# The seven products of an FFN pair in three PSUM banks instead of one bank for each product

## The chip, the cores and the metric

One core of a Trainium2 chip runs the whole program. The metric is the device time of one execution in microseconds; the kernel before was run three times and takes 2764.28 us in the median (2762.7 to 2765.19).

## The reference

One inference step of a two-layer network over 640 tokens (512 of a sample, 128 of a prompt) with 1024 channels. Each layer is an FFN half-step, a mixer (a Fourier group beside an attention) and a second FFN half-step. The change touches the FFN alone:

```python
def _swiglu(h, wg, wu, wd):
    return (jax.nn.silu(h @ wg) * (h @ wu)) @ wd
...
h = _rmsnorm(x, p["norm_ffn1"]) * (1 + sc1) + sh1
x = x + 0.5 * g1 * _swiglu(h, p["w_ffn1_gate"], p["w_ffn1_up"], p["w_ffn1_down"])
```

with D_MODEL = 1024 and D_FF = 2816. There are four such FFN steps (two in each of two layers).

## The kernel before, in words

The 2816 hidden channels of an FFN are 22 tiles of 128; gate and up of one tile are a *pair*. So there are 22 pairs in each of the four steps, 88 in all. The two projections of a pair are not computed as four half-size block products (two halves of the tokens, two halves of the 1024 input channels for gate and up) but by seven, in the manner of Strassen and Winograd. The kernel names them P1 to P7. With the partial sums U2 = P1 + P6 and U3 = U2 + P7 the four results are

- gate, second half of the tokens (c11) = P1 + P2
- gate, first half (c12) = U2 + P5 + P3
- up, first half (c22) = U3 + P5
- up, second half (c21) = U3 + P4

A product is 4 steps of 128 input channels, and each step is three matmuls, since weights and activations are split in a high and a low part (high by high, low by high, high by low): 12 matmuls of 320 or 322 columns. The two extra columns carry the shift of the modulation. `product` (L649) issues the three matmuls, `up_product` (L770) a whole product.

TensorE's order in `cycle` (L806) for pair g is P2, P6, P5, P7, then P1 of pair g+1, then P4 and P3. The first pair of a step starts with P1, P2 and P3 mixed (`first_products`). In some chunks matmuls that make modulation vectors (`mods`, L706) stand between P1 and P4: two loads of 8 matmuls in each of the chunk's pairs 0 to 3, and at its pair 4 two transposes (`mod_turn`). The list MADE says which chunks do so: 0, 1 and 2 of steps 0 and 2 and chunk 0 of step 1.

The 22 pairs of a step are cut in four chunks of 5 or 6 (SIZES). After a chunk's pairs its *down* tiles follow: 8 output tiles of 128 channels over the chunk's hidden channels (`down_tiles`), in the PSUM pairs `pair(j)`. `chunk_of` says of a pair which chunk it is in and whether it is the first or the last of it.

Each product has its own PSUM bank: `up_bank` (L182) deals the banks 0 to 5 in turn, and a product that takes a bank again waits until the earlier product in it was read. Banks 6 and 7 serve the norm and the modulation.

Around the products, for each pair, with the lines of the profile:

- SP loads the raw weights of the pair (`pair_load`, after lo_22 of the pair two before), and behind the last pair of a chunk the first down tiles (`down_load`).
- POOL makes the sums of weight blocks that the scheme needs, three instructions (`weight_sums`, L624, L628, L631), into `sums_raw`. It starts when VectorE has read the sums of the pair before (lo_s, lo_34).
- ScalarE rounds weights to the high part: hi_11 (L1190), hi_12 (L1195), hi_22 (L1204), hi_s (L1216, after L628), hi_34 (L1226), and hi_down (L1237) for the down tiles. It also copies P1 out of its bank (`copy_a1`, L1316), applies silu (L1321), the up bias (L1327) and rounds the result (`a_part`, L1333).
- VectorE makes the low parts (lo_11, lo_12, lo_22, lo_s, lo_34, lo_down, and a_lo in `a_rest`: all L1706) and puts the results together: c11 (L1859), u2 (L1864), u2_p5 (L1870), u3 (L1875), c22 (L1880), c21 (L1884), the scaling by the norm of up (L1890) and of gate (L1900), c12 (L1895) and the product of both (`gated`, L1905).

Each engine works its queue in the order in which it is written, so an instruction that waits holds up everything behind it. VectorE's order in a pair that is neither first nor last: c12, gate scaling (of the pair before), lo_11 of the next, lo_34, gated (before), c11, u2, lo_12 (next), u2_p5, a_rest (before), u3, c22, lo_s (next), c21, up scaling, lo_22 (next). ScalarE's: hi_11 (next), hi_34, silu (before), hi_12 (next), a_part (before), hi_s (next), copy_a1 (next), hi_22 (next), up bias.

Of the kernel before, what the change touches and what calls it, by code (L numbers as in the profile page):

```python
# [34 lines left out]
KT = D // P  # L35
# [4 lines left out]
HALF = T // 2  # L40
# [137 lines left out]
NAMES = {n: of for of, n in DONE.items()}  # L178
UP_BANKS = 6


def up_bank(pair, name):  # L182

    f, t = divmod(pair, PAIRS)
    first = f * PAIRS + FIRSTS[f][chunk_of(pair)[0]]
    return (DONE[pair, name] - DONE[first, "P1"]) % UP_BANKS

# [53 lines left out]
def build(nc, i, o):  # L241
    ctx = ExitStack()
    with ctx:  # L243
# [112 lines left out]
        p1_copy, u_sum, p5_sum = lat_std[:, 0:TB - HALF], sq[:, 0:TB - HALF], std[:, 0:HALF]  # L356
        even32, odd32 = ta, tb
# [40 lines left out]
        s_a1, s_u2, s_u25, s_u3 = sem("p1_copied"), sem("sum_p1_p6"), sem("sum_p1_p6_p5"), sem("sum_p1_p6_p7")  # L398
# [245 lines left out]
        def _(pe):  # L644
# [4 lines left out]
            def product(outs, whi, wlo, xhi, xlo, first, last):  # L649

                for n, (out, v) in enumerate(zip(outs, xhi)):
                    nc.tensor.matmul(out, whi, v, start=first, stop=False)  # L652
                for out, v in zip(outs, xlo):
                    nc.tensor.matmul(out, whi, v, start=False, stop=False)  # L654
                for out, v in zip(outs, xhi):
                    mm = nc.tensor.matmul(out, wlo, v, start=False, stop=last)  # L656
                return mm
# [112 lines left out]
            def up_product(g, name, cols, weights, xhi, xlo, before=None):  # L770

                b, n = up_bank(g, name), DONE[g, name]
                first = g - g % PAIRS + FIRSTS[g // PAIRS][chunk_of(g)[0]]
                if n - DONE[first, "P1"] >= UP_BANKS:
                    held, which = NAMES[n - UP_BANKS]
                    pe.wait_ge({"P1": s_a1, "P2": s_c11, "P6": s_u2, "P5": s_c22, "P7": s_u3, "P4": s_c21,
                                "P3": s_c12}[which], held + 1)
                for i, (whi, wlo) in enumerate(weights):
                    if before:
                        before(i)  # L780
                    mm = product([bank(b, 0, cols)], whi, wlo, [xhi[i]], [xlo[i]], i == 0, i == KT // 2 - 1)
                mm.then_inc(s_product, 1)
# [10 lines left out]
            def ffn_step(l, f, nn):  # L793
# [5 lines left out]
                def p1(g):  # L799
                    pe.wait_ge(s_lo11, g + 1)  # L800
                    c, first, _ = chunk_of(g)
                    if first:
                        pe.wait_ge(s_xupd, xupd0 + KT * c - 1)
                    up_product(g, "P1", ext, unit(0), second_half(h_hi, 0), second_half(h_lo, 0))

                def cycle(g, following, c, n):  # L806
                    start = g == g0

                    def p3():
                        pe.wait_ge(s_lo34, g + 1)  # L810
                        up_product(g, "P3", HALF, unit(5), first_half(h_hi, 1), first_half(h_lo, 1))
# [3 lines left out]
                    else:  # L815
                        pe.wait_ge(s_lo12, g + 1)
                        up_product(g, "P2", ext, unit(1), second_half(h_hi, 1), second_half(h_lo, 1))
# [3 lines left out]
                               (lambda i: pe.wait_ge(s_tlo, step * KT // 2 + i + 1)) if start else None)  # L821
                    up_product(g, "P5", HALF, unit(3), differences(t_hi, 0, HALF), differences(t_lo, 0, HALF))
                    if start:
                        norm_columns(nn)
                    pe.wait_ge(s_lo34, g + 1)
                    up_product(g, "P7", HALF, unit(6), first_half(h_hi, 0), first_half(h_lo, 0))
# [6 lines left out]
                    pe.wait_ge(s_lo22, g + 1)  # L833
                    up_product(g, "P4", ext, unit(2), differences(t_hi, TB, TW), differences(t_lo, TB, TW))
# [14 lines left out]
                def down_tiles(c):  # L849
# [3 lines left out]
                    def part(j, ks):  # L853
                        out = halves(pair((j + 1) % 3))
# [308 lines left out]
        def _(act):  # L1163
# [148 lines left out]
            def copy_a1(g):  # L1312
                act.wait_ge(s_product, DONE[g, "P1"])
                act.wait_ge(s_u2, g)
                act.wait_ge(s_tlo, (g // PAIRS + 1) * KT // 2)
                nc.scalar.activation(p1_copy, bank(up_bank(g, "P1"), 0, TB - HALF), ACT.Copy).then_inc(s_a1, 1)  # L1316
# [7 lines left out]
            def up_bias(g):  # L1324
                act.wait_ge(s_usc, g + 1)
                for n, (v,) in groups(ub[:, 0:T]):
# [8 lines left out]
            def ffn_step(l, f, nn):  # L1335
# [3 lines left out]
                def cycle(g, c, n):  # L1339
# [11 lines left out]
                    if not first:  # L1351
                        a_part(g - 1)
                    if last:
                        hi_down(step, c, 0)
                    elif g == g0:
# [4 lines left out]
                    else:  # L1360
                        hi_s(g + 1)
                        copy_a1(g + 1)
# [306 lines left out]
        def _(dve):  # L1669
# [185 lines left out]
            def c11(g):  # L1855
                dve.wait_ge(s_product, DONE[g, "P2"])
                dve.wait_ge(s_a1, g + 1)
                dve.wait_ge(s_prod, g)
                tt(ga[:, HALF:TB], bank(up_bank(g, "P2"), 0, TB - HALF), p1_copy, ALU.add).then_inc(s_c11, 1)  # L1859

            def u2(g):
                dve.wait_ge(s_product, DONE[g, "P6"])
                dve.wait_ge(s_c21, g)
                tt(u_sum, bank(up_bank(g, "P6"), 0, TB - HALF), p1_copy, ALU.add).then_inc(s_u2, 1)  # L1864

            def u2_p5(g):
                dve.wait_ge(s_product, DONE[g, "P5"])
                dve.wait_ge(s_u2, g + 1)
                dve.wait_ge(s_c12, g)
                tt(p5_sum, bank(up_bank(g, "P5"), 0, HALF), u_sum[:, 0:HALF], ALU.add).then_inc(s_u25, 1)  # L1870

            def u3(g):
                dve.wait_ge(s_product, DONE[g, "P7"])
                dve.wait_ge(s_u25, g + 1)
                tt(u_sum[:, 0:HALF], bank(up_bank(g, "P7"), 0, HALF), u_sum[:, 0:HALF], ALU.add).then_inc(s_u3, 1)  # L1875

            def c22(g):
                dve.wait_ge(s_u3, g + 1)
# [475 lines left out]
```

## Time and profile before

| | |
|---|---|
| median of 3 runs | 2764.28 us |
| span of the profiled execution | 2759.8 us |
| TensorE busy | 2689.4 us, 97% |
| VectorE busy | 2017.3 us, 73% |
| ScalarE busy | 1216.1 us, 44% |
| POOL busy | 622.6 us, 23% |

The span runs from the first to the last instruction; the device time of a run is some 4.5 us more. Busy shares are averages over the whole program, in which the mixers and the down tiles load the engines differently from the FFN pairs. Matmuls are pipelined: one lasts 0.31 us by its row, while the next starts 0.15 us after it, so the pace is read from starts.

### The profile page before, as it was taken

How to read it: one execution, taken by the hardware profiler on the slowest of the kernel's cores; microseconds unless marked ns; L12 is line 12 of the kernel's file. 1: busy time of each engine (PE TensorE's matmuls, PEld its weight loads, DVE VectorE, ACT ScalarE, POOL GpSimd, SP SyncE). 2: the span in 40 equal slices, each digit the busy share in tenths (PEclk: the TensorE clock that was granted, in tenths of full speed). 3: DMA queues.
4: the chain of work that ended last, by engine and by line, in shares of the span. 5: the costliest groups of instructions: out<-in, count | busy, mean ns of one | idle time of the engine just before them, and what ended most of it. 6: DMA issues, size and time to landing. Idle time of an engine off the chain costs nothing. (4 is left out here: it accounts for less than half of the span.)

```text
span 2759.8 us, 44748 instructions
## 1 busy us (share of the span) xinstructions
PE 2689.4 (97%) x17878; PEld 2536.0 (92%) x17878; DVE 2017.3 (73%) x2736; ACT 1216.1 (44%) x1998; POOL 622.6 (23%) x323
## 2 busy tenths in 40 slices
PE   6999999999999999999999999999999999999997
PEld 3999999977799999999989999999778999999997
DVE  6878878766534788887888879787664358776876
ACT  5533435556422543343564335355563236443433
POOL 1322422022100124232321413210220002242230
PEclk9999999999999999999999999999999999999999
DMA  6445432210121253423224444322101222212312
GB/s 239 152 147 161 146 123 68 72 56 26 43 84 63 92 168 116 130 99 109 93 101 152 139 159 145 102 75 67 46 27 64 74 65 85 92 63 84 105 49 77
DMA packets 86446, 273.02 MB, mean 99 GB/s; under 512 B 8736, under 2 KB 10016, under 8 KB 86112
## 3 DMA queue, kind: packets, MB, share of 16 engines
q1 hardware_dynamic: 84800, 265.60, 29.1%
q10 hardware_dynamic: 1440, 4.56, 0.5%
q8 instruction: 143, 2.34, 0.4%
q14 instruction: 63, 0.52, 0.1%
HBM read 267.21 MB, written 2.92 MB: 98 GB/s over the span
## 5 line engine op out<-in xcount | busy, mean ns | idle before, releaser
L624 POOL TENSOR_TENSOR sums_raw<-raw_pairs 128x1024 f32<-128x1024 f32 x88 | 238.3, 2708 | 1627.9 <-DVE weights_lo L1706 1050.2
L652 PE MATMUL ps<-h_hi,weights_hi 128*128 128x322 f32 (+1 forms) x1408 | 440.3, 313 | 8.6 <-DVE t_lo L1706 3.1
L656 PE MATMUL ps<-h_hi,weights_lo 128*128 128x322 f32 (+1 forms) x1408 | 437.4, 311 | 0.0
L654 PE MATMUL ps<-h_lo,weights_hi 128*128 128x322 f32 (+1 forms) x1408 | 436.8, 310 | 0.0
L1706 DVE TENSOR_TENSOR weights_lo<-sums_raw,weights_hi 128x1024 fp32r<-128x1024 f32 (+2 forms) x296 | 329.7, 1114 | 56.5 <-ACT weights_hi L1237 26.7
L652 PE MATMUL ps<-t_hi,weights_hi 128*128 128x322 f32 (+1 forms) x1056 | 332.2, 315 | 5.3 <-DVE h_lo L1706 5.3
L652 PE MATMUL ps<-a_hi,weights_hi 128*128 128x320 f32 x1408 | 325.1, 312 | 3.3 <-DVE tmp L1884 2.5
L656 PE MATMUL ps<-t_hi,weights_lo 128*128 128x322 f32 (+1 forms) x1056 | 327.5, 310 | 0.0
L654 PE MATMUL ps<-t_lo,weights_hi 128*128 128x322 f32 (+1 forms) x1056 | 326.4, 309 | 0.0
L654 PE MATMUL ps<-a_lo,weights_hi 128*128 128x320 f32 x1408 | 321.5, 309 | 0.0
L656 PE MATMUL ps<-a_hi,weights_lo 128*128 128x320 f32 x1408 | 321.5, 309 | 0.0
L652 PEld LDWEIGHTS ps<-h_hi,weights_hi 128*128 128x128 f32 x1408 | 265.9, 189 | 16.6 <-issue 10.6
L1706 DVE TENSOR_TENSOR weights_lo<-raw_pairs,weights_hi 128x512 fp32r<-128x512 f32 x264 | 266.7, 1013 | 14.5 <-ACT weights_hi L1190 14.5
L656 PEld LDWEIGHTS ps<-h_hi,weights_lo 128*128 128x128 f32 x1408 | 266.3, 189 | 0.0
L654 PEld LDWEIGHTS ps<-h_lo,weights_hi 128*128 128x128 f32 x1408 | 266.3, 189 | 0.0
L652 PEld LDWEIGHTS ps<-a_hi,weights_hi 128*128 128x128 f32 x1408 | 234.2, 188 | 15.9 <-issue 11.9
L654 PEld LDWEIGHTS ps<-a_lo,weights_hi 128*128 128x128 f32 x1408 | 235.9, 188 | 0.0
L656 PEld LDWEIGHTS ps<-a_hi,weights_lo 128*128 128x128 f32 x1408 | 235.7, 188 | 0.0
L1678 DVE TENSOR_TENSOR mix_w_lo<-raw,mix_w_hi 128x1024 fp32r<-128x1024 f32 (+3 forms) x92 | 132.8, 1443 | 137.1 <-ACT mix_w_hi L1171 135.0
L652 PEld LDWEIGHTS ps<-t_hi,weights_hi 128*128 128x128 f32 x1056 | 198.6, 188 | 17.0 <-issue 10.3
L1216 ACT ACTIVATE weights_hi<-sums_raw 128x1024 fp32r<-128x1024 f32 x88 | 93.3, 1060 | 273.6 <-POOL sums_raw L628 152.8
L1237 ACT ACTIVATE weights_hi<-sums_raw 128x640 fp32r<-128x640 f32 (+1 forms) x120 | 94.4, 786 | 243.2 <-PE ps L656 213.1
(273 smaller groups left out, 5680.6 us busy)
## 6 DMA issues: line engine op xcount, KB each, us to landing
raw_pairs<-in_w_up SPq DMA_DIRECT2D x87, 1024.0 KB, 4.9
wm<-in_w_mod SPq DMA_DIRECT2D x88, 512.0 KB, 3.9
raw<-in_w_merge SPq DMA_DIRECT2D x32, 704.0 KB, 4.0
sums_raw<-in_w_down SPq DMA_DIRECT2D x56, 384.0 KB, 3.2
wm<-in_w_mod SPq DMA_DIRECT2D x80, 256.0 KB, 3.0
sums_raw<-in_w_down SPq DMA_DIRECT2D x64, 320.0 KB, 3.0
raw<-in_w_in SPq DMA_DIRECT2D x16, 512.0 KB, 3.6
raw<-in_w_out SPq DMA_DIRECT2D x16, 512.0 KB, 3.5
```

The costliest lines, as they stand in the source:

```text
L624: nc.gpsimd.tensor_tensor(sums_raw[:, UNIT:3 * UNIT].rearrange("p (s c) -> p s c", s=2), w.rearrange("p (s c) -> p s c", s=2)[:, :, 0:UNIT ...
L652: nc.tensor.matmul(out, whi, v, start=first, stop=False)
L654: nc.tensor.matmul(out, whi, v, start=False, stop=False)
L656: mm = nc.tensor.matmul(out, wlo, v, start=False, stop=last)
L1216: nc.scalar.activation(weights_hi[:, 3 * UNIT:5 * UNIT], sums_raw[:, 2 * UNIT:4 * UNIT], ACT.Copy).then_inc(s_his, 1)
L1237: nc.scalar.activation(weights_hi[:, w:w + n * P], down_raw(step, c, j), ACT.Copy).then_inc(s_dhi, 1)
L1678: tt(w_lo[s][:, 0:w], raw[s][:, 0:w], w_hi[s][:, 0:w].bitcast(F32), ALU.subtract).then_inc(s_split, 1)
L1706: return tt(out, whole, hi.bitcast(F32), ALU.subtract)
```

## The change

A pair is *lone* if it is the first of its chunk; all others are *joint*. Lone pairs keep separate banks and sums, at fixed bank numbers (P4 takes P6's bank, P7 takes P1's). A joint pair uses three banks, alternating with the next joint pair's three:

- P2 is accumulated onto P1 in P1's bank, which gives c11 there.
- ScalarE copies P1 from that bank into a second bank before P2 starts. P6 is accumulated there, which gives U2; ScalarE copies 320 columns of it to SBUF (`copy_u2`). Then P7 is accumulated onto it, which gives U3, again copied by ScalarE (`copy_u3`). Then P4, which gives c21.
- P5 goes to a third bank. c22 is that bank plus the copy of U3. Then P3 is accumulated onto P5, and c12 is the bank plus the copy of U2.

VectorE thus has no u2, u2_p5 and u3 in joint pairs; c11 and c21 multiply their bank by the norm while reading it, and the two scalings after that cover only the first half (320 columns). VectorE's c22, scaling and c21 come after lo_s of the next pair. The down tiles take the PSUM pairs in another turn, and their first tile waits for c11 instead of c22 and c21.

The diff, cut to its core:

```diff
+FIRST_BANKS = {"P1": 0, "P2": 5, "P3": 3, "P4": 4, "P5": 2, "P6": 4, "P7": 0}
+def lone(pair):
+    return chunk_of(pair)[1]
 def up_bank(pair, name):
+    if lone(pair):
+        return FIRST_BANKS[name]
+    f = pair // PAIRS
+    other = (pair % PAIRS - FIRSTS[f][chunk_of(pair)[0]]) % 2
+    return {"P1": 0, "P2": 0, "P5": 2, "P3": 2, "P6": 4, "P7": 4, "P4": 4}[name] + other
...
@@ TensorE, cycle @@
                         pe.wait_ge(s_lo12, g + 1)
+                        if not lone(g):
+                            pe.wait_ge(s_a1, g + 1)
                         up_product(g, "P2", ...)
...
+                    else:
+                        pe.wait_ge(s_u2c, joint_count(g))
                     up_product(g, "P7", ...)
                     if following:
                         p1(g + 1)
...
+                    else:
+                        pe.wait_ge(s_u3c, joint_count(g))
                     up_product(g, "P4", ...)
...
                         pe.wait_ge(s_lo34, g + 1)
+                        if not lone(g):
+                            pe.wait_ge(s_c22, g + 1)
                         up_product(g, "P3", ...)
@@ TensorE, down_tiles @@
-                        out = halves(pair((j + 1) % 3))
+                        out = halves(pair(j % 3))
                             if j == 0:
-                                pe.wait_ge(s_c22, last + 1)
-                                pe.wait_ge(s_c21, last + 1)
+                                pe.wait_ge(s_c11, last + 1)
@@ ScalarE @@
+            def copy_u2(g):
+                act.wait_ge(s_product, DONE[g, "P6"])
+                act.wait_ge(s_c12, g)
+                nc.scalar.activation(u2_copy, bank(up_bank(g, "P6"), 0, HALF), ACT.Copy).then_inc(s_u2c, 1)
+            def copy_u3(g):
+                act.wait_ge(s_product, DONE[g, "P7"])
+                act.wait_ge(s_c22, g)
+                nc.scalar.activation(u3_copy, bank(up_bank(g, "P7"), 0, HALF), ACT.Copy).then_inc(s_u3c, 1)
@@ ScalarE, cycle @@
                     if not first:
+                        copy_u2(g)
                         a_part(g - 1)
                     if last:
                         hi_down(step, c, 0)
+                        copy_u3(g)
...
                     else:
                         hi_s(g + 1)
+                        if not first:
+                            copy_u3(g)
                         copy_a1(g + 1)
@@ VectorE, cycle @@
                     c11(g)
-                    u2(g)
+                    if first:
+                        u2(g)
                     if following:
                         lo_12(g + 1)
-                    u2_p5(g)
+                    if first:
+                        u2_p5(g)
...
-                    if not first:
+                    if first:
+                        u3(g)
+                        c22(g)
+                    else:
                         a_rest(g - 1)
-                    u3(g)
-                    c22(g)
                     if last:
                         lo_down(step, c, 0)
                     else:
                         lo_s(g + 1)
-                    c21(g)
-                    up_scaled(g)
+                    if first:
+                        c21(g)
+                        up_scaled(g)
+                    else:
+                        c22(g)
+                        up_scaled(g)
+                        c21(g)
```

## Rows read from the trace of the kernel before

**Rows 1.** The page, its head and its part 1: busy time of each engine

```profile
span 2759.8 us, 44748 instructions
...
PE 2689.4 (97%) x17878; PEld 2536.0 (92%) x17878; DVE 2017.3 (73%) x2736; ACT 1216.1 (44%) x1998; POOL 622.6 (23%) x323
```

**Rows 2.** Waits of TensorE: who waited for whom, us, times, longest

```profile
PE ps L706 <- DMA wm_start<-in_w_mod: 18.9, 13, 14.2
...
PE ps L652 <- DVE weights_lo L1706: 3.0, 3, 1.3
...
PE ps L652 <- DVE tmp L1884: 2.5, 2, 2.2
```

**Rows 3.** Timeline of TensorE: start, duration; P2, P7's end, P4, P3, P2

```profile
1294.59 0.31 PE L652 MATMUL ps<-h_hi,weights_hi 128*128 128x322 f32 x1
...
1301.53 0.31 PE L656 MATMUL ps<-h_hi,weights_lo 128*128 128x320 f32 x1
...
1303.45 0.31 PE L652 MATMUL ps<-t_hi,weights_hi 128*128 128x322 f32 x1
...
1305.21 0.30 PE L652 MATMUL ps<-h_hi,weights_hi 128*128 128x320 f32 x1
...
1306.98 0.31 PE L652 MATMUL ps<-h_hi,weights_hi 128*128 128x322 f32 x1
```

**Rows 4.** Timelines of VectorE, POOL and ScalarE beside the same pair

```profile
1295.09 0.48 DVE L1895 TENSOR_TENSOR tmp<-ps,tmp 128x320 f32<-128x320 f32 x1
1295.68 0.83 DVE L1900 TENSOR_TENSOR tmp<-tmp,r_one 128x642 f32<-128x642 f32 x1
1296.42 0.69 DVE L1706 TENSOR_TENSOR weights_lo<-raw_pairs,weights_hi 128x512 fp32r<-128x512 f32 x1
1297.02 1.22 DVE L1706 TENSOR_TENSOR weights_lo<-sums_raw,weights_hi 128x1024 fp32r<-128x1024 f32 x1
...
1299.92 1.87 DVE L1706 TENSOR_TENSOR weights_lo<-raw_pairs,weights_hi 128x512 fp32r<-128x512 f32 x1
...
1304.47 1.39 DVE L1706 TENSOR_TENSOR weights_lo<-sums_raw,weights_hi 128x1024 fp32r<-128x1024 f32 x1
...
1298.41 2.83 POOL L624 TENSOR_TENSOR sums_raw<-raw_pairs 128x1024 f32<-128x1024 f32 x1 [10.46 <-DVE weights_lo L1706]
1301.32 1.62 POOL L628 TENSOR_TENSOR sums_raw<-sums_raw,raw_pairs 128x512 f32<-128x512 f32 x1
...
1302.97 1.06 ACT L1216 ACTIVATE weights_hi<-sums_raw 128x1024 fp32r<-128x1024 f32 x1 [3.21 <-POOL sums_raw L628]
1303.94 0.42 ACT L1316 ACTIVATE tmp<-ps 128x322 f32<-128x322 f32 x1
```

**Rows 5.** Timeline of TensorE in a chunk that makes modulation vectors: before P4

```profile
305.89 1.07 PE L706 MATMUL ps<-wm,cond 128*32 128x256 f32 x16
306.89 0.41 PE L652 MATMUL ps<-t_hi,weights_hi 128*128 128x322 f32 x1
```

**Rows 6.** Timelines of TensorE and ScalarE: a last pair's P2, its hi_down

```profile
1121.78 0.31 PE L652 MATMUL ps<-h_hi,weights_hi 128*128 128x322 f32 x1
...
1129.42 0.85 ACT L1237 ACTIVATE weights_hi<-sums_raw 128x768 fp32r<-128x768 f32 x1 [1.17 <-DMA sums_raw<-in_w_down]
```

**Rows 7.** Timelines of VectorE and POOL at 934 us, ahead of the second step

```profile
934.19 0.49 DVE L1709 SCALAR_TENSOR_TENSOR tmp<-tmp 128x320 f32<-128x320 f32 x1
934.60 2.69 DVE L1726 TENSOR_TENSOR tmp<-tmp 128x320 f32<-128x320 f32 x1
...
934.39 2.54 POOL L624 TENSOR_TENSOR sums_raw<-raw_pairs 128x1024 f32<-128x1024 f32 x1 [223.06 <-DVE mix_w_lo L1678]
```

**Rows 8.** Timelines of ScalarE and TensorE, step 0's second pair: hi_12, P7's start

```profile
70.55 0.62 ACT L1195 ACTIVATE weights_hi<-raw_pairs 128x512 fp32r<-128x512 f32 x1
...
70.71 0.31 PE L652 MATMUL ps<-h_hi,weights_hi 128*128 128x320 f32 x1
```

**Rows 9.** Busy time in a stretch of down tiles: each engine, (instructions)

```profile
1360.00:1395.00 35.00, 35.00 (x237) 35.00 (x237) 27.48 (x54) 21.69 (x39) 0.00 (x0) 0.99 0.24 72
```

More of the change, by code:

```diff
@@ L647, in _, with product @@
                 pe.sem_inc(started, START)
-            def product(outs, whi, wlo, xhi, xlo, first, last):
+            def product(outs, whi, wlo, xhi, xlo, first, last, onto=False):
                 for n, (out, v) in enumerate(zip(outs, xhi)):
-                    nc.tensor.matmul(out, whi, v, start=first, stop=False)
+                    nc.tensor.matmul(out, whi, v, start=first and not onto, stop=False, skip_group_check=onto)
                 for out, v in zip(outs, xlo):
-                    nc.tensor.matmul(out, whi, v, start=False, stop=False)
+                    nc.tensor.matmul(out, whi, v, start=False, stop=False, skip_group_check=onto)
                 for out, v in zip(outs, xhi):
-                    mm = nc.tensor.matmul(out, wlo, v, start=False, stop=last)
+                    mm = nc.tensor.matmul(out, wlo, v, start=False, stop=last, skip_group_check=onto)
                 return mm
@@ L770, in up_product @@
             def up_product(g, name, cols, weights, xhi, xlo, before=None):
[L772 to L777, printed above, removed]
+                b, onto = up_bank(g, name), not lone(g) and name not in ("P1", "P5")
                 for i, (whi, wlo) in enumerate(weights):
@@ L780, in up_product @@
                         before(i)
-                    mm = product([bank(b, 0, cols)], whi, wlo, [xhi[i]], [xlo[i]], i == 0, i == KT // 2 - 1)
+                    mm = product([bank(b, 0, cols)], whi, wlo, [xhi[i]], [xlo[i]], i == 0, i == KT // 2 - 1, onto)
                 mm.then_inc(s_product, 1)
@@ L803, in p1 @@
                         pe.wait_ge(s_xupd, xupd0 + KT * c - 1)
+                    elif not lone(g - 1):
+                        if lone(g - 2):
+                            pe.wait_ge(s_usum, lone_count(g - 2) * 3)
+                        else:
+                            pe.wait_ge(s_c11, g - 1)
                     up_product(g, "P1", ext, unit(0), second_half(h_hi, 0), second_half(h_lo, 0))
@@ L1856, in c11 @@
                 dve.wait_ge(s_product, DONE[g, "P2"])
-                dve.wait_ge(s_a1, g + 1)
                 dve.wait_ge(s_prod, g)
-                tt(ga[:, HALF:TB], bank(up_bank(g, "P2"), 0, TB - HALF), p1_copy, ALU.add).then_inc(s_c11, 1)
+                if lone(g):
+                    dve.wait_ge(s_a1, g + 1)
+                    ins = tt(ga[:, HALF:TB], bank(up_bank(g, "P2"), 0, TB - HALF), p1_copy, ALU.add)
+                else:
+                    ins = tt(ga[:, HALF:TB], bank(up_bank(g, "P2"), 0, TB - HALF), r_one[:, HALF:TB], ALU.mult)
+                ins.then_inc(s_c11, 1)
             def u2(g):
@@ L1882, in c21 @@
+                tt(ub[:, 0:HALF], bank(up_bank(g, "P5"), 0, HALF), whole, ALU.add).then_inc(s_c22, 1)
             def c21(g):
                 dve.wait_ge(s_product, DONE[g, "P4"])
-                tt(ub[:, HALF:TB], bank(up_bank(g, "P4"), 0, TB - HALF), u_sum, ALU.add).then_inc(s_c21, 1)
+                if lone(g):
+                    ins = tt(ub[:, HALF:TB], bank(up_bank(g, "P4"), 0, TB - HALF), u_sum, ALU.add)
+                else:
+                    ins = tt(ub[:, HALF:TB], bank(up_bank(g, "P4"), 0, TB - HALF), r_one[:, HALF:TB], ALU.mult)
@@ L1892, in c12 @@
             def c12(g):
                 dve.wait_ge(s_product, DONE[g, "P3"])
-                dve.wait_ge(s_u25, g + 1)
-                tt(ga[:, 0:HALF], bank(up_bank(g, "P3"), 0, HALF), p5_sum, ALU.add).then_inc(s_c12, 1)
+                if lone(g):
+                    dve.wait_ge(s_usum, lone_count(g) * 3 - 1)
+                    whole = p5_sum
+                else:
+                    dve.wait_ge(s_u2c, joint_count(g))
+                    whole = u2_copy
+                tt(ga[:, 0:HALF], bank(up_bank(g, "P3"), 0, HALF), whole, ALU.add).then_inc(s_c12, 1)
@@ L1899, in gate_scaled @@
                 dve.wait_ge(s_c12, g + 1)
-                tt(ga, ga, r_one[:], ALU.mult).then_inc(s_gsc, 1)
+                if lone(g):
+                    tt(ga, ga, r_one[:], ALU.mult).then_inc(s_gsc, 1)
+                else:
+                    tt(ga[:, 0:HALF], ga[:, 0:HALF], rstd[:, 0:HALF], ALU.mult).then_inc(s_gsc, 1)
             def gated(g):
```

70 lines of the change are left out of this document (50 added, 20 removed).

## The prediction

> **What bounds the kernel now.** I read the page's first lines, then the list of what TensorE waited for, then the order of time of one FFN pair. TensorE is busy 2689.4 of 2759.8 us [rows 1], and the largest wait is the loading at the start, 18.9 us; inside the FFN the waits to speak of are weights_lo 3.0 and c21 (tmp L1884) 2.5 us [rows 2]. So nothing that makes VectorE quicker can give back more than some 6 us. The question is whether TensorE starts to wait. An FFN pair is a fixed train of products: in the pair of rows 3, with t0 at its first matmul of P2 (1294.59), P4 starts at 8.86, P3 at 10.62, the next pair at 12.39: 1.77 us a product, seven back to back [rows 3]. Times below are from such a t0.
>
> **What goes and what comes.** In each of the 72 joint pairs (88 less 16 lone ones, which open a chunk) VectorE loses u2, u2_p5 and u3 and half the width of two scalings; ScalarE gains two copies of 320 columns, which I price as the copy of P1, 0.42 us [rows 4]. Both engines have room. What costs are three new waits of TensorE inside a pair, since products now add onto a bank that ScalarE must copy first:
> - P7 waits for copy_u2 after P6. One product (P5, 1.77 us) stands between, the copy needs 0.42, and ScalarE is free: hidden.
> - P4 waits for copy_u3 after P7. In a middle pair P1 of the next pair stands between. In a chunk's last pair nothing does.
> - P3 waits for c22, which VectorE now does behind lo_s of the next pair.
> P2's wait for the copy of P1 (now into a bank) has P4 and P3 as cover, 3.5 us; no row shows ScalarE writing a bank, but anything from 0 to 3 us is hidden. Other queues: nothing of SP's or POOL's is moved, but SP's pair load and so the down load behind it come after lo_22, which comes earlier.
>
> **Last pairs (16).** P7's last matmul ends at 7.25 (1301.53 + 0.31) [rows 3]. A hand-over between engines takes 0.03 to 0.05 (POOL's L628 ends at 1302.94, ScalarE's L1216 starts at 1302.97 [rows 4]). So copy_u3 runs 7.29 to 7.71 and P4 starts at 7.76; four products after t0, at 7.09, it could have started. A matmul after a gap is 0.10 longer, 0.41 for 0.31 [rows 5]. Loss 0.67 + 0.10 = 0.77 a pair; in three pairs the two transposes of mod_turn stand before P4, which I take as 0.2 of cover: 13 x 0.77 + 3 x 0.57 = 11.7 us. ScalarE does the down tile's L1237 ahead of copy_u3; in one chunk it ends at 1130.27, 8.5 behind that pair's t0 (1121.78) [rows 6], which would make the loss 1.9. It waits for a DMA issued after lo_22 of the pair, and that comes some 1.5 us earlier here, so I leave it out; it is the upper bound (+18 us in all). The lower bound is that no copy goes below 0.42 less a few hundredths.
>
> **Middle pairs, first joint one of a chunk.** copy_u3 stands behind hi_s of the next pair on ScalarE (L1216), and hi_s waits for POOL's sums, which wait for lo_34. Row by row: lo_34 ends 1298.24 (3.65), POOL's L624 1301.24, L628 1302.94, L1216 1304.03 (9.44) [rows 4]. The pair before is lone and does what it does now, so these stay. copy_u3 then runs 9.35 to 9.77, P4 starts at 9.82 instead of 8.86: 0.96 + 0.10, and P3's wait for c22 adds some 0.03 (lo_s ends at 11.27 [rows 4], c22 after it takes 0.48, 11.7, and P3 is due at 11.69). Loss 1.09. Where a chunk makes modulation vectors, 16 matmuls of 1.07 us stand between P1 and P4 already, and P4 starts at about 9.96 [rows 5]: there nothing is lost. By MADE and SIZES that covers 21 of the 56 middle pairs. Uncovered and first in chunks 1 to 3 are 8: 8.7 us.
>
> **Middle pairs behind those.** Here VectorE comes to lo_34 sooner. Its work before t0 is done (c21 and lo_22 hang on P4, which has ended at -1.6; lo_22 ends at -0.2), so c12 starts when P3 ends, 0.16 behind the next product's start (as P7 does, 7.25 against 7.09), with the hand-over at 0.20, and takes 0.48; the scaling of 320 instead of 642 columns about 0.49 (0.83 less 322 columns at the pace between 320 and 642, 0.48 and 0.83 [rows 4]); lo_11 0.69; lo_34 1.22: 1.80 to 3.02, against 3.65 in rows 4. ScalarE's part of it, hi_34, is done by 1.7 by the same count. So everything behind is 0.63 earlier: L1216 ends at 8.81, copy_u3 at 9.14, P4 starts at 9.18. Loss 0.31 + 0.10 and 0.05 for P3 behind c22: 0.46. There are 22 uncovered ones and 4 with only the two transposes before P4 (half): 22 x 0.46 + 4 x 0.24 = 11.1 us.
>
> That the distance from lo_34 to L1216 stays needs one more look. VectorE's L1706 of 512 columns takes 1.87 beside L624 and 0.69 otherwise, and ends 0.55 after L624 does [rows 4]: the two engines shut each other out for whole instructions. Without u2_p5 between them, lo_12 and a_lo come back to back while L628 waits. Who goes first? At 934.39 L624 waits for a running L1709 (to 934.68), the next VectorE instruction is already there at 934.60, and L624 ends at 936.93, L1726 only at 937.29 [rows 7]: POOL goes in between. So L628 keeps its place. The Trainium skill, page "SBUF — State Buffer", section "SBUF: two separate sides", calls this port pair an exclusive lock that whoever starts first holds for the whole instruction; who is next when both wait it does not say. Were it VectorE, the sum would be 28 us more (second rival); by the row it is as above.
>
> **First joint pair of a step (4).** There silu comes late (an activation table is loaded before it), hi_12 (L1195) behind it ends at 71.17, and copy_u2 stands behind both: 71.08 to 71.50, while P7 starts at 70.71 [rows 8]. P7 starts at 71.55: 0.84 + 0.10. What follows is covered or moves with it. 4 x 0.94 = 3.8 us. In step 3 no modulation covers P4 and more is lost, but that pair and those behind it already have most of the 3.0 us of weights_lo [rows 2], which the new wait takes over; I count it like the rest.
>
> **Gains.** Down tile 0 waits for c11 instead of c21: 2.5 [rows 2] go. Against that, in the last pair of chunk 3 of step 1 POOL works for the next step, lo_down is shut out by its last sum and P3 waits for c22 about 1.2, an estimate. Net -1.3.
>
> **Sum.** 11.7 + 8.7 + 11.1 + 3.8 - 1.3 = 34.0 us, against the profiled span of 2759.8, around which lie 4.5 us to the median of 2764.28. Prediction 2764.3 + 34.0 = 2798.3, so 2798 us.
>
> **Rivals.**
> - Fewer waits (2783): each link of the chain from P3's end to copy_u3 is known to a few hundredths, and the middle pairs lose only 0.31 before the restart. If the chain were 0.3 shorter, 11.1 us would fall to nothing and 8.7 to 6. For it: nothing in rows; against: the links are measured. 0.13.
> - VectorE first at the port: a_lo before L628 puts the sums 0.74 later: 26 + 8 pairs and 4 barely covered ones (0.6), 27.6 us, so 2826. Rows 7 speak against it. With it I count a down load that does not come earlier (+18, 2816). Together 0.15.
> - Not slower: the waits come as said, but matmuls get quicker because VectorE reads banks half as often. The place is the train itself: 72 x 84 = 6048 matmuls, 12.39 us for 84, 0.1475 each [rows 3]; from 34.0 / 6048 = 5.6 ns each it would cancel the loss. Against it: in a stretch of down tiles, where VectorE reads a bank twice in 5 us, 237 matmuls take 35.0 us, 0.148 [rows 9], the same within 1 ns. Time then 2764 or less. 0.05.
> - The change does not do what it says (the copies run early and no wait shows): P7's end, the copy and P4 in the last pairs follow by the code, so this would need them hidden by something unseen; -2 to +4 us, 0.04.
>
> **Numbers.** My forecast, 2789 to 2808, has 0.63. The range reaches to part of the first two rivals: 2781 to 2816. About 0.2% is 5.5 us, what a measurement of this kernel can tell from no change. Within that: 0.05; faster: 0.04; slower: 0.91.
>
> **What would show it.** In the profile of after: TensorE's share falls to about 96%; its waits name ScalarE's copies (tmp or ps of the new L13xx lines) with about 50 waits of 0.3 to 1.0 us, in the last pairs 16 of 0.67; in step 0, chunks 0 to 2, the middle pairs keep their period; VectorE's busy time falls by about 72 x 2.1 = 150 us (three of 0.48 and two times 0.34) without any effect on the end. Wrong would be: waits on VectorE's c22 as the largest group, a period of 12.39 in uncovered pairs, or a matmul pace other than 0.1475.

## The result, and the profile after

The changed kernel takes 2805.8 us in the median, the kernel before 2764.7 beside it: a ratio of 1.0153 [1.0139, 1.0167], slower by 41 us. The forecast was 2798, with 2781 to 2816 as its range and 0.91 on slower. The profiled execution has a span of 2803.2 us against 2759.8 [rows 1], 43.4 more. In each run since, the time of an execution is some 1.8 us above its span; by that the profiled execution of the kernel before took some 2761.6 us, 2.7 below the median, and that of the changed kernel (2805.0) lies 0.8 below its own. So the traces differ by 2 us more than the medians, and the 4.5 us given ahead between span and device time are no constant.

The page's head and part 1 of the changed kernel, which answer to rows 1:

```profile
span 2803.2 us, 44604 instructions
...
PE 2706.5 (97%) x17878; PEld 2537.4 (91%) x17878; DVE 1958.4 (70%) x2520; ACT 1268.0 (45%) x2142; POOL 620.9 (22%) x323
```

TensorE still issues 17878 matmuls; VectorE has 216 instructions less (three in each of 72 joint pairs) and ScalarE 144 more (two copies in each). Next the waits of TensorE in the changed kernel (who waited for whom: us in total, times, longest), which answer to rows 2:

```profile
PE ps L668 <- ACT tmp L1368: 23.0, 46, 1.6
PE ps L668 <- ACT tmp L1363: 4.4, 4, 2.0
...
PE ps L668 <- DVE weights_lo L1763: 1.7, 2, 0.8
...
PE ps L668 <- DVE tmp L1946: 1.5, 2, 1.0
```

L1368 is copy_u3, L1363 copy_u2, L1946 c22. None of the three was waited for before, and c21 and half of weights_lo are gone from the list. The sum of these lines is smaller than the loss: a wait's idle time doesn't hold the slower restart behind it, and a short second delay in the same pair (P3 behind c22, 0.05 in the pair below) shows as no idle time at all. So this list says little about c22; experiment 1 does.

One uncovered middle pair of the changed kernel (no modulation matmuls ahead of its P4), later in its chunk, with t0 = 1326.55 (timelines; start, duration; TensorE first, then its weight load, then the other engines), which answers to rows 3 and 4:

```profile
1326.55 0.31 PE L668 MATMUL ps<-h_hi,weights_hi 128*128 128x322 f32 x1
...
1335.83 0.39 PE L668 MATMUL ps<-t_hi,weights_hi 128*128 128x322 f32 x1 [0.25 <-ACT tmp L1368]
...
1337.72 0.38 PE L668 MATMUL ps<-h_hi,weights_hi 128*128 128x320 f32 x1
...
1335.80 0.19 PEld L668 LDWEIGHTS ps<-t_hi,weights_hi 128*128 128x128 f32 x1 [0.48 <-issue]
...
1332.64 1.62 POOL L644 TENSOR_TENSOR sums_raw<-sums_raw,raw_pairs 128x512 f32<-128x512 f32 x1
...
1328.36 1.22 DVE L1763 TENSOR_TENSOR weights_lo<-sums_raw,weights_hi 128x1024 fp32r<-128x1024 f32 x1
...
1330.82 2.29 DVE L1763 TENSOR_TENSOR weights_lo<-raw_pairs,weights_hi 128x512 fp32r<-128x512 f32 x1
1333.04 1.91 DVE L1763 TENSOR_TENSOR a_lo<-tmp,a_hi 128x640 fp32r<-128x640 f32 x1
1335.39 1.78 DVE L1763 TENSOR_TENSOR weights_lo<-sums_raw,weights_hi 128x1024 fp32r<-128x1024 f32 x1 [0.45 <-ACT weights_hi L1250]
1337.10 0.48 DVE L1946 TENSOR_TENSOR tmp<-ps,tmp 128x320 f32<-128x320 f32 x1
...
1334.30 1.06 ACT L1250 ACTIVATE weights_hi<-sums_raw 128x1024 fp32r<-128x1024 f32 x1 [2.93 <-POOL sums_raw L644]
1335.27 0.42 ACT L1368 ACTIVATE tmp<-ps 128x320 f32<-128x320 f32 x1
```

The chain runs from VectorE over POOL and ScalarE to TensorE. VectorE's lo_34 (1328.36) lets POOL begin its sums; POOL's L644 ends at 1334.26, ScalarE's hi_s (L1250) starts at 1334.30, copy_u3 (L1368) behind it ends at 1335.69, 9.14 behind t0; P4 follows at 9.28 instead of 8.86 [rows 3]. c22 (L1946) stands behind lo_s (1335.39) on VectorE, ends at 11.03, and P3 follows at 11.17 instead of 10.62. The next pair starts at 13.02 instead of 12.39.

A last pair of a chunk (t0 = 1136.72): the end of P7, P4, and the copy between them.

```profile
1143.67 0.31 PE L672 MATMUL ps<-h_hi,weights_lo 128*128 128x320 f32 x1
1144.60 0.39 PE L668 MATMUL ps<-t_hi,weights_hi 128*128 128x322 f32 x1 [0.62 <-ACT tmp L1368]
...
1144.01 0.44 ACT L1368 ACTIVATE tmp<-ps 128x320 f32<-128x320 f32 x1 [0.69 <-PE ps L672]
```

The second pair of step 0 (t0 = 65.65), which answers to rows 8: the table load, silu, hi_12, copy_u2, and P7 behind it.

```profile
68.71 1.28 ACT L1373 ACT_TABLE_LOAD   x1
70.01 1.02 ACT L1373 ACTIVATE tmp<-tmp 128x512 f32<-128x512 f32 x2
70.93 0.62 ACT L1229 ACTIVATE weights_hi<-raw_pairs 128x512 fp32r<-128x512 f32 x1
71.45 0.42 ACT L1363 ACTIVATE tmp<-ps 128x320 f32<-128x320 f32 x1
...
72.01 0.39 PE L668 MATMUL ps<-h_hi,weights_hi 128*128 128x320 f32 x1 [0.79 <-ACT tmp L1363]
```

### The profile page after: what moved, and what is told of

Read it like the earlier page. It is cut to its first block and busy times, and to the rows that moved or that the text cites. A ratio compares the mean times of both kernels' runs of the same rounds, so it can differ in the third digit from the quotient of the medians.

```text
span 2803.2 us, 44604 instructions
## 1 busy us (share of the span) xinstructions
PE 2706.5 (97%) x17878; PEld 2537.4 (91%) x17878; DVE 1958.4 (70%) x2520; ACT 1268.0 (45%) x2142; POOL 620.9 (22%) x323
## 5 line engine op out<-in xcount | busy, mean ns | idle before, releaser
L1763 DVE TENSOR_TENSOR weights_lo<-sums_raw,weights_hi 128x1024 fp32r<-128x1024 f32 (+2 forms) x296 | 349.6, 1182 | 96.8 <-ACT weights_hi L1271 46.4
L1763 DVE TENSOR_TENSOR weights_lo<-raw_pairs,weights_hi 128x512 fp32r<-128x512 f32 x264 | 291.1, 1105 | 19.0 <-ACT weights_hi L1224 14.5
L1250 ACT ACTIVATE weights_hi<-sums_raw 128x1024 fp32r<-128x1024 f32 x88 | 93.4, 1061 | 264.6 <-POOL sums_raw L644 157.6
```

The lines of the kernel that those rows point to most:

```text
L1250: nc.scalar.activation(weights_hi[:, 3 * UNIT:5 * UNIT], sums_raw[:, 2 * UNIT:4 * UNIT], ACT.Copy).then_inc(s_his, 1)
L1763: return tt(out, whole, hi.bitcast(F32), ALU.subtract)
```

## Where the 43 us are

Taken from the starts of the products in both traces, the period of each pair (from its P2 to the next pair's P2, or to the end of P3 in a last pair), after less before, in the groups of the prediction:

| group | predicted, us | measured, us |
|---|---|---|
| 16 last pairs, without what c22 adds in one | 11.7 | 13.5 |
| 8 uncovered first joint pairs | 8.7 (1.09 each) | 9.9 (1.23 each) |
| 22 uncovered later ones, 4 with two transposes | 11.1 | 13.0 (19 of 0.62, 3 of -0.13, 4 of 0.40) |
| 4 first joint pairs of a step | 3.8 | 6.1 (3 of 1.01, one of 3.03) |
| end of step 1: c21's wait goes, P3 waits for c22 | -1.3 | -2.7 (-4.0 and +1.3) |
| other starts of down tiles | 0 | -2.2 |
| 18 covered and 16 lone pairs, the rest of the down tiles | 0 | 0.8 |
| the two mixers, the start, the end | 0 | 5.1 |
| sum | 34.0 | 43.5 |

The sum differs from 43.4 by rounding. The first four lines are the new waits, 42.5 us where 35.3 were forecast. The gains at the down tiles (the fifth and sixth) are 4.9 where 1.3 were forecast, and 5.9 lie outside both.

## The experiments

Times are medians; each ratio is to the kernel before, measured beside it.

**1. copy_u3 ahead of hi_s.** ScalarE's queue in a middle pair:

```diff
-                        hi_s(g + 1)
                         if not first:
                             copy_u3(g)
+                        hi_s(g + 1)
```

> The changed kernel (2805.8 us) with one thing moved: in middle pairs ScalarE copies U3 ahead of hi_s of the next pair, not behind it. Theory (two waits in a row; the later one decides): the copy ends at 7.7 after the pair's first matmul instead of 9.14, so P4 starts back to back at 8.86 to 8.9 and the 46 waits on the copy of U3 nearly go; but P3 still waits for c22, which VectorE does behind lo_s and which ends at about 11.03, so P3 stays at about 11.17 (instead of 10.62). The period of an uncovered middle pair stays near 13.0, the 23 us of waits take VectorE's c22 as their cause, and the time stays within 3 us of 2805.8. Rival (the copy of U3 behind hi_s alone is what is paid): the loss of the uncovered middle pairs, 9.9 + 11.8 + 1.6 us, goes and the time is about 2782. The last pairs (16 waits of about 0.67 and the restart) stay as they are in both.

Measured: 2806.1 us, ratio 1.0153 [1.0138, 1.0168], the same as the changed kernel. The waits, and P4 and P3 of the pair above (t0 = 1326.67 here):

```profile
PE ps L668 <- DVE tmp L1946: 19.2, 36, 1.1
PE ps L668 <- ACT tmp L1368: 12.2, 16, 1.9
```

```profile
1335.54 0.31 PE L668 MATMUL ps<-t_hi,weights_hi 128*128 128x322 f32 x1
...
1337.84 0.39 PE L668 MATMUL ps<-h_hi,weights_hi 128*128 128x320 f32 x1 [0.38 <-DVE tmp L1946]
```

P4 is back at 8.87, without idle time; P3 stays at 11.17. Thirty of the 46 waits on the copy are gone, and 36 now stand on c22. The uncovered middle pairs lose as much as before (0.63 and 1.25 in the mean): the wait for c22 alone costs all of it. Removing the largest line of the list of waits gained nothing, because another wait behind it ended as late.

**2. c22 ahead of lo_s alone.** VectorE's queue; the copy stays behind hi_s:

```diff
                         a_rest(g - 1)
+                        c22(g)
...
                         lo_s(g + 1)
-                        c22(g)
                         up_scaled(g)
                         c21(g)
```

> The other half of the experiment with both early: only VectorE's c22 goes ahead of lo_s (and lo_down), while ScalarE's copy of U3 stays behind hi_s (and hi_down). Theory (two waits in a row, each of which alone is enough for most of the loss): c22 then ends at about 9.6 behind the copy (9.14), P3 is due at 11.1 and waits no more, but P4 still starts at 9.28, 0.42 late, and with the restart the later uncovered middle pairs lose 0.49 instead of 0.62, the first joint ones of a chunk about 1.1 instead of 1.23; the last pair whose P3 waited for c22 gets 1.3 back: 19 x 0.13 + 8 x 0.13 + 1.3 = 4.8 us less, about 2801. Rival (the wait for c22 is the main one): 20 us or more less, 2786 or below.

Measured: 2797.9 us, ratio 1.0115 [1.0099, 1.0132]. In the trace the later uncovered pairs lose 0.48 (expected 0.49), the first joint ones 1.10 (1.1), and the last pair of step 1 is 1.3 shorter, as expected. VectorE now waits for the copy itself:

```profile
1337.78 0.49 DVE L1946 TENSOR_TENSOR tmp<-ps,tmp 128x320 f32<-128x320 f32 x1 [0.84 <-ACT tmp L1368]
```

The median is lower than 2801. The executions of this kernel spread from 2793.7 to 2802.0, more than the others', and the profiled one is the longest. In it two last pairs (of chunk 1 in steps 0 and 2) lose 3.2 and 1.4 more than the other last pairs with transposes, for the reason given below (a late load of the down tiles); in the first of them the granted clock is also low (0.51) behind the wait.

**3. Both.** The two edits, and in last pairs copy_u3 ahead of hi_down (c22 is then ahead of lo_down too):

```diff
                     if last:
-                        hi_down(step, c, 0)
                         copy_u3(g)
+                        hi_down(step, c, 0)
```

> As the experiment with the copy of U3 ahead of hi_s, and besides VectorE's c22 right behind a_rest, ahead of lo_s (and of lo_down in last pairs), and in last pairs the copy of U3 ahead of hi_down. Theory: P4 and P3 both start back to back in the middle pairs (c22 ends at about 9.0, P3 is due at 10.62), so the losses of the uncovered middle pairs go, 9.9 + 11.8 + 1.6 us, and with them the 1.0 of the one pair whose hi_down came late and the 1.0 of the last pair whose P3 waited for c22: 2805.8 - 25.3, about 2780.5. lo_s comes 0.5 later, which nothing waits for. Rival (the port that VectorE and POOL share, or lo_s and lo_22 coming later, makes a new wait in every pair): from 0.2 a pair upwards, that is 2790 or more, with waits on weights_lo.

Measured: 2776.2 us, ratio 1.0046 [1.0031, 1.0061]. The uncovered middle pairs are at their old period, 0.00 in all 27 and 0.00 in the four with transposes; what stays of the waits on the copy of U3 is the 16 last pairs:

```profile
PE ps L668 <- ACT tmp L1368: 9.2, 16, 0.6
```

So either wait alone was enough for most of the loss: taking the first away gave 0, the second 8 (3 in its trace, the late loads included), both 30 us. It came 4.3 below the expectation; 2.9 of that is step 3's chunk 0, which I had left out and which gets that much back, and the other 1.4 are not placed.

**4. Another order of products in last pairs.** On top of experiment 3, P6, P2, P7, P5, P4, P3 in the last pair of a chunk (and copy_u2 ahead of hi_12 there; c22 also waits for P5):

```diff
+        names = ("P6", "P2", "P7", "P5") if last else ("P2", "P6", "P5", "P7")
...
+                    if last:
+                        p2()
+                        p7()
...
-                    up_product(g, "P7", HALF, unit(6), first_half(h_hi, 0), first_half(h_lo, 0))
+                    if not last:
+                        p7()
```

> As the experiment with the copy of U3 and c22 early, and besides in the last pair of each chunk the products in the order P6, P2, P7, P5, P4, P3, so that one product stands between P6 and P7 and one between P7 and P4 (the copies need 0.42 of 1.77 us each). Theory (the last pairs pay because nothing stands between P7 and P4, 0.67 a pair and the restart): the 16 waits go, 9.1 + 3.1 + 2.1 us less what the early c22 and copy took back already, some 12.5 to 13.5 us: 2767 to 2768, the kernel before within 4 us. Rival (P2 second in the last pair makes c11 and silu late for the down tiles, or P6 waits for the copy of P1 there): waits of 0.5 or more stay in last pairs, 2773 or more.

Measured: 2763.5 us, ratio 0.9998 [0.9988, 1.0007], 12.7 less than experiment 3, as expected (12.5 to 13.5). A last pair (t0 = 1125.90, at P6): P7, P4, and the two copies.

```profile
1129.44 0.31 PE L670 MATMUL ps<-h_hi,weights_hi 128*128 128x320 f32 x1
...
1132.98 0.32 PE L670 MATMUL ps<-t_hi,weights_hi 128*128 128x322 f32 x1
...
1128.55 0.42 ACT L1379 ACTIVATE tmp<-ps 128x320 f32<-128x320 f32 x1
...
1131.42 0.44 ACT L1384 ACTIVATE tmp<-ps 128x320 f32<-128x320 f32 x1 [0.51 <-PE ps L674]
```

P7 starts 3.54 and P4 7.08 behind t0: two and four products, nothing between them. Each copy has one product as cover and needs a quarter of it. Fourteen of the last pairs are within 0.02 of their time before, the other two at +0.37 and -0.34. This kernel has the whole change in it, three banks for a joint pair and 216 instructions of VectorE less, and is as fast as the kernel before: in its trace the starts of the down tiles gave 5.7 us, against 2.8 lost in the pairs (most of it P7 behind copy_u2 in a step's second pair) and 3.9 in the mixers, of which more below.

**5. Silu's table early.** On top of experiment 4, one silu of a single column behind the root of a step's norm:

```diff
                         root_columns(nn)
+                        nc.scalar.activation(first_exp[:], eps[:], ACT.Silu)
```

> As the experiment with the other order of products in last pairs, and besides ScalarE computes one silu of a single column early in a step's first pair, so that its activation table is there before the first real silu (hi_12 and copy_u2 stand behind that one, and P7 of a step's second pair waits for copy_u2: 4 waits, 4.3 us, longest 2.0). Theory: these four waits go, 3 x 1.0 in steps 0 to 2 and about 2 in step 3, where the kernel before loses some of it too: 4 to 5 us less than 2763.5, so 2758 to 2760, below the kernel before (2764.0) by 4 to 6. Rival (the table load only moves in front of another thing that TensorE waits for at the start of a step, or ScalarE loads another table in between and the load comes back): 2763.5 within 1.5.

Measured: 2759.3 us, ratio 0.9979 [0.9970, 0.9988]: 0.2% below the kernel before, and below experiment 4 by 4.2 us. The table load, and copy_u2 and P7 of step 0's second pair:

```profile
57.77 1.28 ACT L1422 ACT_TABLE_LOAD   x1
...
69.88 0.42 ACT L1379 ACTIVATE tmp<-ps 128x320 f32<-128x320 f32 x1
...
70.92 0.31 PE L670 MATMUL ps<-h_hi,weights_hi 128*128 128x320 f32 x1
```

The load stands where ScalarE had nothing to do, copy_u2 is done 0.62 before P7, and the pairs of steps 0 to 2 lose 0.00 instead of 1.00. In step 3 0.7 of 2.0 stays. The profiled execution (2754.6) is the shortest of the eleven, 4.7 below their median.

**6. The same in the kernel before.**

> The control: the kernel before with nothing but that early silu. In the kernel before the late silu holds up hi_12, but TensorE loses to it only in step 3 (part of the 3.0 us of waits for weights_lo). Theory (the new wait on copy_u2, not the table as such, is what the changed kernel pays in steps 0 to 2): 1 to 3 us less than 2764.0, so 2761 to 2763. Rival (the table load delays TensorE in every step of either kernel, so that the gain of the early silu has nothing to do with the change): 4 us or more, 2760 or less.

Measured: 2763.8 us, ratio 0.9998 [0.9989, 1.0007]. Neither theory's number came: the trace shows 1.2 us less, all in step 3's chunk 0 and nothing in steps 0 to 2, and that is too little for the medians. That the table load costs either kernel 4 us is excluded; it costs where copy_u2 stands behind it.

**7. The order of two waits.** TensorE in the changed kernel, and likewise ahead of P7 and P3:

```diff
-                    pe.wait_ge(s_lo22, g + 1)
                     if lone(g):
                         pe.wait_ge(s_usum, lone_count(g) * 3 - 2)
                     else:
                         pe.wait_ge(s_u3c, joint_count(g))
+                    pe.wait_ge(s_lo22, g + 1)
```

> The changed kernel with the order of two waits swapped ahead of P4, P7 and P3 on TensorE: first the one on the copy (or c22), which comes last, then the one on the weights, which has long come. Nothing else differs. In the changed kernel the time from the end of the copy to TensorE's first matmul behind it is 0.14 to 0.15, while the kernel before shows 0.05 where TensorE waits for weights. Theory A (the place of the late wait among the two decides): 0.05 here too, some 55 stalled waits of 0.09 less, 2801 to 2803. Theory B (what the wait is for decides, a copy by ScalarE or a sum by VectorE out of a bank, not its place): 0.14 stays and the time is 2805.8 within 1.

Measured: 2800.8 us, ratio 1.0135 [1.0120, 1.0150], 5.0 less. The same pair (t0 = 1325.74), with the weight load of P4 and the copy:

```profile
1334.93 0.41 PE L668 MATMUL ps<-t_hi,weights_hi 128*128 128x322 f32 x1 [0.15 <-ACT tmp L1368]
...
1334.93 0.19 PEld L668 LDWEIGHTS ps<-t_hi,weights_hi 128*128 128x128 f32 x1 [0.42 <-ACT tmp L1368]
...
1334.46 0.42 ACT L1368 ACTIVATE tmp<-ps 128x320 f32<-128x320 f32 x1
```

The copy ends at 1334.88 and P4 starts 0.05 later; in the changed kernel it was 0.14 (1335.69 to 1335.83), and there the weight load is put down to "issue", here to the copy. It holds for all 51 stalled pairs without modulation matmuls before P4: 0.14 to 0.15 in the changed kernel, 0.05 to 0.06 here. What came back is less, since the second matmul now follows after 0.25 instead of 0.22: 0.04 in a last pair, 0.07 in an uncovered middle one and 0.10 in a step's second pair, some 3.4 us in all. Another 1.2 in this trace is the late down load of chunk 1 of step 0, which didn't occur in it. Theory A stands.

**8. The old wait of the down tiles put back.**

```diff
                                 pe.wait_ge(s_c11, last + 1)
+                                pe.wait_ge(s_c22, last + 1)
+                                pe.wait_ge(s_c21, last + 1)
```

> The changed kernel (2805.8 us) with one part undone: the first down tile of a chunk waits for c22 and c21 again, as in the kernel before, where this wait cost 2.2 us behind the last pair of step 1 and a stretch at half the clock after it. Theory (that wait went because VectorE, with less to do, has c21 early, not because the wait was taken out): in the changed kernel c21 ends 1.03 us before the first matmul of the down tiles in each of the 16 chunks, so the wait costs nothing and the time is 2805.8 within 1.5. Rival (taking the wait out is the gain): 2.5 to 4 us more, 2808 to 2810, with a wait on c21.

Measured: 2804.1 us, ratio 1.0143 [1.0127, 1.0158], 1.7 below the changed kernel, where the expectation gave 1.5, and with no wait on c21. c21 behind the last pair of step 1, and the first matmul of the down tiles:

```profile
1378.47 0.49 DVE L1955 TENSOR_TENSOR tmp<-ps,r_one 128x322 f32<-128x322 f32 x1
...
1380.00 0.46 PE L668 MATMUL ps<-a_hi,weights_hi 128*128 128x320 f32 x2
1380.30 0.45 PE L670 MATMUL ps<-a_lo,weights_hi 128*128 128x320 f32 x2
```

c21 has been done for 1.04 us. In the changed kernel the gain at this place comes from VectorE being earlier, not from the wait that was taken out. The margin is partly bought, though: in that pair P3 itself waits 1.3 us for c22. Where c22 is early and P3 is not held, c21 is done only 0.30 and 0.23 ahead of the first down matmul (experiments 2 and 3), and in experiment 4 it ends 0.23 behind it; there the wait would have held TensorE.

## Why the prediction was right, and where its sizes were off

**The mechanism.** TensorE bounds the kernel, VectorE's work is beside it, and new waits inside the pair cost time: that held, and experiments 3 to 5 took the waits away one group after the other and came back to the time before. Two things in it did not hold. P7's wait for copy_u2 is hidden except in a step's second pair, as forecast, but P3's wait for c22, priced as an addition of 0.03 to 0.05 to that for copy_u3, costs 0.63 and 1.25 by itself (experiment 1), more than the copy alone with 0.48 and 1.10 (experiment 2). And TensorE's share stayed at 97% where 96 was named as a sign; its busy time rose by 17 us. The covered pairs lose 0.01 in the mean, 0.05 to 0.07 in the first joint one of four chunks. By its steps:

**The chain up to the copy** was right to 0.03: lo_34's end 3.03 (forecast 3.02), hi_s's end 8.81 (8.81), copy_u3's end 9.14 (9.14). The copies take 0.44 and 0.42 (forecast 0.42); the copy of P1 into a bank takes 0.43, 0.44 into SBUF. The forecast that POOL keeps its place at the port held: with lo_12 and a_lo back to back on VectorE, L644 starts at 1332.64, a_lo at 1333.04, and a_lo ends only 0.69 after L644; POOL goes in between, as in [rows 7]; in both cases POOL's row begins before that of the VectorE instruction that it goes ahead of. So the second rival's first half fell. On what the Trainium skill, page "SBUF — State Buffer", section "SBUF: two separate sides", leaves open (who is next), the trace of the changed kernel agrees with the row of before.

**The hand-over to TensorE** was the term mis-sized everywhere: 0.05 assumed, 0.14 to 0.15 measured, and a restart of 0.07 instead of 0.10. That is +0.06 to +0.07 in each stalled start, and twice in a middle pair, since P3 stalls too: 1.23 for 1.09, 0.62 for 0.46 (with P3 at 11.17, 0.55 late, plus the restart), 0.82 for 0.77. Experiment 2 parts the two in a middle pair: the copy alone costs 0.48 and 1.10 (0.41 and 1.06 in the sum), c22 behind it another 0.14 and 0.13 (0.05 and 0.03). In the first joint pair the sum also slipped: lo_s's end at 11.27 and c22's 0.48 give 11.75, not 11.7, and no hand-over was added. I had taken the hand-over between ScalarE and POOL [rows 4] for TensorE's. Experiment 7 shows what the difference is: the late wait is the second of two.

**First joint pair of step 3.** Forecast 0.94, with a sentence that more is lost there, but that this pair and those behind it have that loss already. The pair lost 3.0; the three behind it came to -0.4 together where 1.4 stood in the sum, and the chunk's last pair lost 0.50 for 0.77. The five together lost 3.15 us, and 3.09 stood in the sum, so setting one against the other was right. The share named was not: of the 3.0 us on weights_lo [rows 2] only the 1.3 of one wait lie in these pairs, the rest in the first pairs of steps 1 and 3, where they stay (1.7). And that the five agree so closely is in part luck: at the sizes measured elsewhere they would have lost 3.7.

**A late load of the down tiles** was left out with 18 us as its bound. It came in one of the 16 last pairs of this execution (chunk 1 of step 0), where it costs 1.2 us: hi_down waits 3.0 us for its load, and copy_u3 stands behind it.

```profile
241.35 0.74 ACT L1271 ACTIVATE weights_hi<-sums_raw 128x640 fp32r<-128x640 f32 x1 [3.04 <-DMA sums_raw<-in_w_down]
242.00 0.42 ACT L1368 ACTIVATE tmp<-ps 128x320 f32<-128x320 f32 x1
...
242.56 0.39 PE L668 MATMUL ps<-t_hi,weights_hi 128*128 128x322 f32 x1 [1.59 <-ACT tmp L1368]
```

It differs between executions: in the traces of experiments 1, 2 and 8 it is 1.5, 3.2 and 1.9 in this pair, in experiment 7 nothing; two other last pairs lose 0.1 to 1.4 to it in some of these traces. With copy_u3 ahead of hi_down (experiments 3 to 5) it doesn't reach P4: no last pair shows it.

**The gain behind step 1** was forecast as the 2.5 us of c21's waits; the place itself gave 4.0. The clock was lower behind the wait, too. TensorE in the kernel before, the first matmuls of those down tiles, then the granted clock (the last column but two) of a stretch there, and of the same place in the changed kernel:

```profile
1357.15 0.62 PE L652 MATMUL ps<-a_hi,weights_hi 128*128 128x320 f32 x2 [2.16 <-DVE tmp L1884]
1357.57 0.73 PE L654 MATMUL ps<-a_lo,weights_hi 128*128 128x320 f32 x2
1358.10 0.73 PE L656 MATMUL ps<-a_hi,weights_lo 128*128 128x320 f32 x2
```

```profile
1357.10:1360.20 3.10, 3.05 (x12) 3.08 (x13) 2.81 (x4) 1.17 (x3) 0.00 (x0) 0.56 0.59 160
```

```profile
1378.60:1381.60 3.00, 3.00 (x22) 3.00 (x21) 1.07 (x3) 1.76 (x3) 0.00 (x0) 1.00 0.48 137
```

Behind 2.16 us of idle time TensorE is granted 0.56 for 3.1 us, most of it at 1.2 instead of 2.4 GHz: two matmuls take 0.53 there (1357.57 to 1358.10), and 0.30 in the same tiles where no gap is ahead of them (experiment 8, 1380.00 to 1380.30). From matmul to matmul the gap was 2.3 longer, the slow stretch took the other 1.7. In the changed kernel there is no gap and the clock is 1.00. The trace of experiment 6 shows the wait and the low clock at this place again; but such a wait does not always have it behind it. In a step's second pair (step 3) P7 waits 2.0 us for copy_u2 in the changed kernel and in experiment 8. The clock behind that wait, first in the one and then in the other (there it falls 1.4 us after P7's start):

```profile
2361.35:2364.40 3.05, 3.05 (x21) 3.05 (x22) 2.59 (x4) 1.46 (x2) 2.89 (x3) 1.00 0.01 3
```

```profile
2361.00:2364.40 3.40, 3.40 (x14) 3.40 (x14) 3.21 (x4) 1.88 (x3) 2.49 (x2) 0.50 0.01 2
```

That pair loses 3.03 with the clock at 1.00 and 3.51 with it at 0.50. So the 1.7 are what the clock took at that place, not the price of any such wait.

The estimate of P3's wait for c22 in the last pair of step 1, 1.2, was right (1.3). The 2.2 at other starts of down tiles were not in the sum; the idle times of 0.31 to 0.37 ahead of three of them, on a_lo and c21, are gone.

**VectorE's busy time** fell by 59 us, not by 150. The instructions that went are worth some 150, as forecast, but those that stayed got longer. One of the groups by line and shape, in the kernel before and in the changed one (busy us, mean ns):

```profile
L1706 DVE TENSOR_TENSOR a_lo<-tmp,a_hi 128x640 fp32r<-128x640 f32 x88 | 111.5, 1267 | 14.0 <-ACT a_hi L1333 14.0
```

```profile
L1763 DVE TENSOR_TENSOR a_lo<-tmp,a_hi 128x640 fp32r<-128x640 f32 x88 | 134.3, 1526 | 17.0 <-ACT a_hi L1386 17.0
```

With the same for the weights (512 columns +24.4, sums of 1024 +19.8) that is 67 us. The other 24 are overlap: rows of VectorE overlap a little at their ends, the busy time counts that once, and with fewer rows there is 26 us less of it. The pair above shows how a row gets longer: VectorE reaches a_lo at 1333.04, while POOL's L644 runs to 1334.26, and a_lo ends 0.69 behind that; the time in which VectorE is shut out counts as busy. That this holds for all of the 67 us is argued from such pairs, not counted.

**Luck.** In the traces the sum was short by 9.5 us: the new waits were 7.2 dearer and 5.9 came from places that were not in it, while 3.6 more was gained at the down tiles. That 2805.8 still lies inside the narrower band (2789 to 2808) owes something to these setting each other off.

**Rivals.** The first was priced at 2783, while its own terms (34.0 less 11.1 and 2.7) give 20.2 us and 2784.5. Quicker matmuls: P2 to P6 takes 1.77 in the changed kernel as before, and in experiment 4, without the waits, the pair of t0 = 1310.09 has a period of 12.40. Fewer waits: 46 on the copy of U3. Neither.

**What stays open.** Some 4 us of the 43 lie in the two mixers, whose code is the same. Their stretches take 477.4 and 477.5 us in the kernel before (477.4 and 477.6 in experiment 6) and 478.0 and 480.7 in the changed one; in the traces of experiments 1 to 5, 7 and 8 they range from 477.0 to 480.7. It is the clock again: in the kernel before and in experiment 6 it falls to 0.50 once in each mixer, in the changed kernel once and three times, in experiment 3 twice and three times (3.1 us more than before in each), in experiment 5 not at all and once. One of these places in the kernel before and in the changed one, from the same work on:

```profile
1925.00:1930.00 5.00, 4.52 (x29) 4.34 (x30) 2.61 (x6) 2.49 (x5) 2.61 (x2) 1.00 0.34 105
```

```profile
1952.60:1957.60 5.00, 4.71 (x19) 4.36 (x20) 2.41 (x6) 1.78 (x4) 2.67 (x2) 0.66 0.32 105
```

Why it falls at this place in one execution and not in another isn't shown by any run here, nor how much of it belongs to the change: two traces of the kernel before agree, and those of the changed one and its variants lie mostly above them. I had no such term in the sum.

## What to carry to other kernels

Work taken off an engine that isn't the bound is worth what its lateness cost the bound, here some 6 us (4.0 and 2.2 at the starts of down tiles); if the price is a wait of the bounding engine within its own train of work, put at least one full unit of other work between the producer and the consumer (experiment 4), and put the small instruction that the wait is for ahead of the large one in its queue (experiments 1 to 3). When two waits in a row end equally late, taking away either one alone shows little; ask which is next before counting a gain. And where a matmul waits for two things, write the wait that ends last first (experiment 7).

## What was not expected of the hardware

- TensorE starts 0.05 us after the event if the late wait is the first of two ahead of a matmul, and 0.14 to 0.15 if it is the second (experiment 7); the second matmul then follows after 0.25 and 0.22, against 0.147 in a running train.
- Behind a wait of 2.16 us TensorE was granted 0.56 over 3.1 us, which took some 1.7 us more; behind one of 2.0 us the clock was 1.00 in one execution and 0.50 in another (the changed kernel and experiment 8).
- An activation table load takes 1.28 us, and the silu behind it starts 0.02 later (68.71 + 1.28 to 70.01); placed in idle time of ScalarE it costs nothing (experiment 5).
